# Four bias buffers, a later split of the narrow units, a residual added by TensorE, and key buffers at other places in the ring

### Which function is being tuned?

```python
h = rmsnorm_2(x, g_mix); proj = h @ w_in            # conv, MoBA, memory inputs and three gates of 1024
y_conv = c_b * causal_dwconv3(c_c * c_x, conv_w, conv_b)
y_moba = moba_attention(qh, kh, vh)
y_mem = memory_cross_attention(q_m, mem_n, w_mem_kv, memq_gain, memk_gain)
merged = (jax.nn.sigmoid(g1 + bg1) * (y_conv @ w_br_conv)
          + jax.nn.sigmoid(g2 + bg2) * (y_moba @ w_br_moba)
          + jax.nn.sigmoid(g3 + bg3) * (y_mem @ w_br_mem))
x = x + merged @ w_o
h2 = rmsnorm_2(x, g_ffn)
a, b = jnp.split(h2 @ w_up, 2, axis=-1)             # 2 x 2816 columns
a = causal_dwconv3(a, ffn_conv_w, ffn_conv_b)
x = x + (jax.nn.silu(a) * b) @ w_down
```

### What was edited?

The gates' bias rows get four buffers of 512 columns in place of two, and are loaded four ahead. Units from 58 on (of those that are split, 58 and 59) are split at most two ahead. The residual of the down projection enters the accumulation as a matmul with the identity, and VectorE does one addition in place of two. In the ring of loads, slot 6 joins at unit 22 (was 19), slot 4 at 27 (as before), slots 5 and 7 at 28 (was 27); the first load into slot 4 waits for the last MoBA scores, the first into slot 5 still for the last MoBA values.

```diff
--- before.py
+++ after.py
@@ -135,11 +135,13 @@
 
 SPLIT_AHEAD = 4
 
+NARROW_AHEAD, NARROW_UNIT = 2, 58
+
 HIDDEN_SLOTS = [9, 10, 11]
 
 EARLY_SLOTS = {4: 8, 5: 7}
 
-RING_GROWS = {19: (6,), 27: (4, 5, 7)}
+RING_GROWS = {22: (6,), 27: (4,), 28: (5, 7)}
 
 CORES = 8
 OWN = S // CORES
@@ -599,7 +601,8 @@
     for u in range(2, nu):
         if u in pl.direct:
             continue
-        at = max(p for p in range(u) if p not in pl.direct) if u <= o else o - 1 if u == o + 1 else o if u <= o + 4 else max(pl.w_prev[u] + 1, u - SPLIT_AHEAD)
+        at = max(p for p in range(u) if p not in pl.direct) if u <= o else o - 1 if u == o + 1 else o if u <= o + 4 else max(
+            pl.w_prev[u] + 1, u - (SPLIT_AHEAD if u - o < NARROW_UNIT else NARROW_AHEAD))
         spread_out = rq < u <= rq + 7
         for half in range(2):
             pl.split_at.setdefault(first_beat[at] + (half + 1 if spread_out else 0), []).append((u, half))
@@ -765,7 +768,7 @@
         u_row = part(68, 0, 512)
         cb_row = part(68, 512, 512)
         merged = gp
-        b_row = xo.rearrange("p (s n) -> p s n", s=2)
+        b_row = [xo[:, 0:512], xo[:, 512:1024], u_row, cb_row]
         tg = view(76, 4, "p (s n) -> p s n", s=2)
         own_hi = a_hi[:, 0:4].rearrange("p k n -> p (k n)")[:, 0:28 * OWN_W].rearrange("p (k n) -> p k n", n=OWN_W)
         own_lo = a_lo[:, 0:4].rearrange("p k n -> p (k n)")[:, 0:28 * OWN_W].rearrange("p (k n) -> p k n", n=OWN_W)
@@ -839,7 +842,7 @@
         own_in = sem("own_in")
         x1_saved = sem("x1_saved")
         own_rows_in = sem("own_rows_in")
-        brow_in = [sem(f"brow_in{i}") for i in range(2)]
+        brow_in = [sem(f"brow_in{i}") for i in range(4)]
 
         y_gained = sem("y_gained")
         mask_ready = sem("mask_ready")
@@ -1056,7 +1059,9 @@
 
                         sp.wait_ge(x1_saved, 16 * NT)
                         sp.wait_ge(normed, count["norm"][norm_all])
-                    elif r < 6 and p is None:
+                    elif r == 4 and p is None:
+                        sp.wait_ge(scores_ready, count["scores"][moba_last])
+                    elif r == 5 and p is None:
 
                         sp.wait_ge(values_ready, count["values"][moba_last])
                     elif r == 6 and p is None:
@@ -1173,11 +1178,16 @@
                     last = len(b["kts"]) - 1
                     if direct:
                         wv = raw_ring[pl.raw_slot[b["u"]]].rearrange("p h (k n) -> p h k n", k=2)
+                        residual = b["name"] == "DN" and b["first"]
+                        if residual:
+                            pe.matmul(bank[0:OWN, 0:n], ident[0:OWN, 0:OWN], x1o[0:OWN, n * b["c"]:n * b["c"] + n],
+                                      start=True, stop=False)
                         for i, (a, q) in enumerate(b["kts"]):
                             between(b, i, last + 1)
                             st = own_x2[:, a - OWN_H] if b["name"] == "UB" else own_act[:, b["g"] % 2, a]
                             mm = pe.matmul(bank[OWN * (i % 2):OWN * (i % 2) + OWN, 0:n], st, wv[:, q // 2, q % 2, 0:n],
-                                           start=b["first"] and i < 2, stop=b["last"] and i >= last - 1)
+                                           start=b["first"] and (i == 1 or i == 0 and not residual),
+                                           stop=b["last"] and i >= last - 1)
                         mm.then_inc(beat_done, 1)
                         return
                     wh, wl = hi_ring[pl.w_slot[b["u"]]], lo_ring[pl.w_slot[b["u"]]]
@@ -1663,8 +1673,8 @@
                 def load_bias(n):
 
                     c0 = D * gates[n]["gi"] + 512 * gates[n]["c"]
-                    act.dma_start(b_row[0:R, n % 2], t_in["b_gate_2"][c0:c0 + 512].rearrange(
-                        "(a d) -> a d", a=1).broadcast_to([R, 512])).then_inc(brow_in[n % 2], 16)
+                    act.dma_start(b_row[n % 4][0:R], t_in["b_gate_2"][c0:c0 + 512].rearrange(
+                        "(a d) -> a d", a=1).broadcast_to([R, 512])).then_inc(brow_in[n % 4], 16)
 
                 last_nsa = max(s["k"] for s in steps if s.get("fam") == "nsa")
                 for b in beats:
@@ -1745,8 +1755,8 @@
                             act.wait_ge(gate_biased, b["n_gate"] + 1)
                             t = tg[0:R, b["n_gate"] % 2]
                             done(A(t, t, ACT.Tanh, scale=0.5), evac_act, "e")
-                            if b["n_gate"] + 2 < len(gates):
-                                load_bias(b["n_gate"] + 2)
+                            if b["n_gate"] + 4 < len(gates):
+                                load_bias(b["n_gate"] + 4)
                         elif name == "DN":
 
                             wait_beat(act, b["b"])
@@ -1773,6 +1783,11 @@
                             else:
                                 m, rms = (R, ffn_rms) if name == "UA" else (P, packed_rms)
                                 done(A(row[0:m], pj[b["bank"]][0:m], ACT.Copy, scale=rms), evac_act, "e")
+                    if name == "Q" and b["last"]:
+
+                        for n, kind in ((2, "cu"), (3, "cb")):
+                            act.wait_ge(turned, count["turn"][max(s["k"] for s in steps if s["kind"] == kind)])
+                            load_bias(n)
                     for k in b["steps"]:
                         step(k)
                     if name == "RG" and b["last"] and b["j"] == 3:
@@ -2002,8 +2017,7 @@
                     elif name == "DN":
                         t = x1o[0:OWN, 512 * b["c"]:512 * b["c"] + 512]
                         dve.wait_ge(low_sum_ready, b["c"] + 1)
-                        link(V.tensor_tensor(t, t, sc[b["bank"]][0:OWN], ALU.add))
-                        e(V.tensor_tensor(t, t, tmp[0:OWN, b["c"]], ALU.add))
+                        e(V.tensor_tensor(t, tmp[0:OWN, b["c"]], sc[b["bank"]][0:OWN], ALU.add))
 
                 def bias_gate(b):
 
@@ -2011,10 +2025,10 @@
                     if b["n_gate"] >= 2:
                         p = [q["b"] for q in beats if q["name"] == "B" and 2 * q["i"] + q["c"] == b["n_gate"] - 2]
                         wait_evac(dve, p[0])
-                    dve.wait_ge(brow_in[b["n_gate"] % 2], 16 * (b["n_gate"] // 2 + 1))
+                    dve.wait_ge(brow_in[b["n_gate"] % 4], 16 * (b["n_gate"] // 4 + 1))
                     dve.wait_ge(mask_ready, 1)
                     done(V.tensor_tensor(tg[0:R, b["n_gate"] % 2], pj[b["bank"]][0:R],
-                                         b_row[0:R, b["n_gate"] % 2], ALU.add),
+                                         b_row[b["n_gate"] % 4][0:R], ALU.add),
                          gate_biased, "gb")
 
                 def convolve(dst, u, w, bias):
```

### What did one profiled run look like?

One profiled execution on the slowest core, in us unless ns is written; L12 is line 12 of the kernel. 1 busy time (PEld: TensorE's weight loads), 2 busy tenths in 40 slices (PEclk: granted clock), 3 DMA queues, 4 the chain that ended last, 5 costly groups with the idle time before them and its releaser, 6 DMA issues. The chain is left out here.

```text
span 735.3 us, 9746 instructions; the slowest of 8 cores (728.3 to 735.3 us)
## 1 busy us (share of the span) xinstructions
PE 646.7 (88%) x3421; PEld 473.2 (64%) x3421; DVE 475.0 (65%) x948; ACT 361.4 (49%) x630; POOL 28.5 (4%) x22
## 2 busy tenths in 40 slices
PE   0388898988999999999999999999879998999876
PEld 0266786766777877878888877787545555544432
DVE  2686683566765576546865468463998779765452
ACT  2675313171545545532255686344857667463331
POOL 0000020060000000000000230000000000000000
PEclk9988999998999999999999999999999999999989
DMA  9996753210010101011017546518783989989991
GB/s 238 344 336 222 218 184 114 90 50 34 1 58 1 58 1 58 1 58 58 5 73 257 181 163 204 230 58 299 266 294 117 344 262 328 354 266 345 338 352 70
DMA packets 22990, 127.38 MB, mean 173 GB/s; under 512 B 2944, under 2 KB 3200, under 8 KB 11424
## 3 DMA queue, kind: packets, MB, share of 16 engines
q1 hardware_dynamic: 19120, 115.56, 46.1%
q10 hardware_dynamic: 3536, 10.94, 4.7%
q0 software_dynamic: 288, 0.28, 0.1%
HBM read 123.36 MB, written 2.36 MB: 171 GB/s over the span
## 5 line engine op out<-in xcount | busy, mean ns | idle before, releaser
L1195 PE MATMUL pj<-w_hi,a_hi 128*128 128x512 f32 (+2 forms) x492 | 204.7, 416 | 9.5 <-DVE a_lo L1869 6.6
L1195 PE MATMUL pj<-w_hi,a_lo 128*128 128x512 f32 (+2 forms) x492 | 194.2, 395 | 0.0
L1195 PE MATMUL pj<-w_lo,a_hi 128*128 128x512 f32 (+2 forms) x492 | 193.4, 393 | 0.0
L913 DVE TENSOR_TENSOR w_lo<-raw,w_hi 128x1024 fp32r<-128x1024 f32 x72 | 86.9, 1239 | 65.4 <-ACT w_hi L1487 64.1
L1195 PEld LDWEIGHTS pj<-w_hi,a_hi 128*128 128x128 f32 (+1 forms) x492 | 91.9, 187 | 34.7 <-issue 11.7
L1195 PEld LDWEIGHTS pj<-w_hi,a_lo 128*128 128x128 f32 (+1 forms) x492 | 90.9, 185 | 24.4 <-issue 1.4
L1195 PEld LDWEIGHTS pj<-w_lo,a_hi 128*128 128x128 f32 (+1 forms) x492 | 91.8, 187 | 18.0 <-issue 1.4
L1487 ACT ACTIVATE w_hi<-raw 128x1024 fp32r<-128x1024 f32 x72 | 73.4, 1053 | 59.3 <-DMA raw<-in_weights 38.3
L1442 PE MATMUL po<-arena 128*128 128x64 f32 (+2 forms) x400 | 50.1, 268 | 11.3 <-DVE arena L2123 6.8
L1442 PEld LDWEIGHTS po<-arena 128*128 128x128 f32 (+1 forms) x400 | 46.0, 182 | 16.3 <-DVE arena L2123 11.4
L2047 DVE TENSOR_REDUCE nmax<-sc 128x1 f32<-128x512 f32 (+5 forms) x76 | 36.1, 504 | 26.1 <-PE sc L1290 22.9
(11 more groups left out here) (265 smaller groups left out, 886.6 us busy)
## 6 DMA issues: line engine op xcount, KB each, us to landing
raw<-in_weights SPq DMA_DIRECT2D x49, 1024.0 KB, 6.8
arena<-in_weights SPq DMA_DIRECT2D x48, 1024.0 KB, 12.7
arena<-in_ada_t SPq DMA_DIRECT2D x12, 1024.0 KB, 21.2
arena<-in_x ACTq DMA_DIRECT2D x4, 512.0 KB, 13.2
arena<-in_x ACTq DMA_DIRECT2D x1, 2048.0 KB, 12.3
x_rows<-arena ACTq DMA_DIRECT2D x4, 512.0 KB, 3.9
arena<-in_mem ACTq DMA_DIRECT2D x1, 1024.0 KB, 10.0
arena<-in_b_gate ACTq DMA_DIRECT2D x6, 136.0 KB
```

The lines of the kernel that those rows point to most:

```text
L913: return V.tensor_tensor(lo[:, z].rearrange("p k n -> p (k n)"), raw_ring[pl.raw_slot[u]][:, half], hi[:, z].rearrange("p k n -> p (k n)") ...
L1195: mm = pe.matmul(dst, st[x], mv[y], start=b["first"] and i == 0 and z == 0, stop=b["last"] and i == last and z == 2)
```

### How long did it take before?

| | us |
|---|---|
| median of 3 runs | 738.16 (737.49 to 784.45) |
| the profiled execution | 737.1 |
| its span on the slowest core | 735.3 |
| spans of the eight cores | 728.3 to 735.3 |
| PE busy | 646.7 (88%) |
| DVE busy | 475.0 (65%) |
| ACT busy | 361.4 (49%) |
| DMA moved | 127.38 MB, mean 173 GB/s |

### What did the forecast say?

TensorE was taken to set the pace in the last 225 us, with the DMA engines full from 660 to 720. Terms: 4.5 + 0.9 + 0.5 = 5.9 us gained, so 732.3 us, range 727.5 to 738.

### Faster or slower?

The edit saved 0.71% of the run time.

Over 10 runs each, the changed kernel takes 732.0 us (730.14 to 734.74) and the kernel before 737.6 us (734.52 to 738.9, and one disturbed run of 784.45 that the comparison leaves out). The ratio is 0.9929, 95% interval 0.991 to 0.9949: 5.2 us less, with 3.8 to 6.6 us inside the interval. The profiled execution took 730.35 us, its slowest core 728.5 us.

What follows compares the result with a forecast made beforehand.

Steps and rivals of the forecast that it cites:

- The main step: Before the narrow units, ScalarE copies the panel ahead of its load wait: first narrow matmul about 3.5 us earlier.
- the clock: At the narrow units, without TensorE's pause about 1 us of slow clock goes as well.
- The end of the kernel: One VectorE addition of 0.68 us goes for each half, in series: 1.4 us less, 0.9 us net.
- The price of the two identity matmuls: In the down projection, two new matmuls with the identity cost TensorE about 0.5 us.
- The ring: In the load queue, waiting for scores and taking two buffers one unit later refills earlier: 0.5 us gain.
- The bias rows: At the gates, the bias rows show no wait to remove: 0 us.
- The rival of the forecast: In the in-order load queue, moved buffers free later, full-stretch weights some 5 us late: about 742 us; no separate chance.

Runs made afterwards that it cites:

- both split at 56: The changed kernel with unit 59 split one unit earlier, in unit 56's turn beside unit 58; median 729.28 us, ratio 0.9865 to the kernel before.

### Why was the prediction right, and which terms were not?

The kernel went from 737.6 to 732.0 us, where 732.3 us was forecast. The main step held: the copy that TensorE waited for now comes ahead of the rounding. The terms were off in both directions, and those that are shown add up to 4.1 us where the forecast had 5.9 us, so the closeness of the total is partly luck.

The main cause of the gain is ScalarE's order of work before the narrow up-projection units (58 and 59). It works through its instructions in order, and the kernel before made it wait 5.4 us for a weight load, and round both units, ahead of the copy that TensorE's next transposes needed. Its lines on the slowest core:

```profile
701.37 0.40 PE L1195 MATMUL pj<-a_hi,a_lo 128*68 128x512 f32 x1
...
703.36 2.00 ACT L1487 ACTIVATE w_hi<-raw 128x1024 fp32r<-128x1024 f32 x2 [5.40 <-DMA raw<-in_weights]
...
706.26 2.00 ACT L1487 ACTIVATE a_hi<-arena 128x1024 fp32r<-128x1024 f32 x2 [0.90 <-DMA arena<-in_weights]
...
708.17 0.67 ACT L1775 ACTIVATE arena<-pj,small 68x512 f32<-68x512 f32 x1
```

The panel was ready at 701.77 and copied at 708.17. Only 1.6 us of this delay are the wait for the first load; 4.8 us are the two roundings with a second, shorter wait between them. So TensorE stood still for 2.6 to 4.5 us on every core, 3.7 us in the mean. With the split two units ahead that wait is zero on all eight cores; with the split four ahead put back alone into the changed kernel it is 3.7 us again, and the stretch from the first direct panel (a UB unit, which is not split) to the end of the narrow units takes 73.3 us in place of 70.1 us. The Trainium skill, "PSUM — Partial Sum Buffer", section "Engine vs sequencer instructions", calls the queues of ScalarE and VectorE strict FIFO. The trace agrees: in the kernel before the copy starts at 708.17, after both roundings, though the last matmul of its panel had started at 701.37.

The forecast gave this step 3.5 us for the earlier start of the narrow units and 1 us for the clock, 4.5 us in all. Measured by the timelines, the first narrow matmul comes 4.9 us earlier and the narrow units take 2.1 us longer with the late split alone, 2.8 us in all; the mean span of the eight cores fell by 2.0 us, give or take 0.9. This is the term that was mis-sized. What failed is that it looked at ScalarE's order and not at VectorE's: splitting later also puts unit 59's low part (2.36 us) behind the convolution of the fifth group (0.98 us and 1.78 us of VectorE). In the changed kernel TensorE waits 1.8 to 2.7 us for it, 2.4 us in the mean. The clock, which was to give back 1 us, costs time in place of that: on six of the eight cores the matmuls then start 0.43 us apart for a while, and not 0.23 us. With unit 59's split one unit earlier that wait is at most 0.1 us, no core shows the slow pace in these units, they take 5.43 us in place of 9.06 us, and the own part is 3.2 us shorter than in the changed kernel. So the change gave back 3.2 us of what it could have gained. The 1 us for the clock is there only then: 5.43 us against a mean of 6.45 us in the five kernels with the old split.

The end of the kernel: 1.4 us less were forecast for the two VectorE additions of 0.68 us, and the time from the start of the last group of down-projection matmuls to the end fell from 7.43 to 6.08 us, 1.35 us less. That term was right. The price of the two identity matmuls was not. They were put at 0.5 us together, with no row to price them; alone in one half of the output rows each takes 1.00 us, 2.0 us together. The Trainium skill, "FP8 and Floating Point Precision", section "TensorE Precision Notes", gives a true FP32 matmul four passes. The trace agrees: the matmuls of the rounded halves, with the same 512 columns, start 0.23 us apart, and four times that is 0.92 us. Of the 2.0 us nothing is visible from the first direct panel to the first narrow unit, where they run (66.15 us with this edit alone, 66.1 to 66.9 us in kernels with the old split): TensorE waited 1.4 us less for a late load further on. The net gain of this part is thus 0.75 to 1.35 us, as up to 0.6 us of the cost may be hidden in the scatter; the mean span fell by 1.0 us, give or take 0.9.

The ring was put at 0.5 us. Its wait of 13.1 us did go, and the bytes moved from 500 to 600 us stayed the same (25.6 MB before, 25.5 MB with the ring's edit alone). From 660 us on the DMA engines are full and set when a unit lands, so an earlier refill of some buffers isn't seen at the end. No gain is shown for it: the mean span fell by 0.5 us, give or take 0.7. The bias rows were put at zero, as no engine waited for them. With four buffers alone the mean span fell by 0.8 us, give or take 0.9, and the weights of the output projection landed about 4 us earlier, so zero is not shown either. The rival of the forecast, late weights by the ring's new order and 742 us, didn't occur: the first narrow unit's load landed 192.4 to 193.1 us into the own part in the four kernels with the new order, and 192.5 to 193.9 us in the four with the old one.

The terms that the timelines show sum to 2.8 + 1.35 = 4.1 us, inside the interval of 3.8 to 6.6 us. The profiled execution of the kernel before was also 0.6 to 1.3 us longer than all others in the stretch up to the first direct panel. No edit reaches that stretch in two of those others, so most of it is scatter; the bias rows may have a part in the rest. Up to 1 us of the gain is thus not assigned.

### What carries over to other kernels?

When a wait for a load sits in an in-order engine, look at what stands behind it in that engine's program: here moving the waiting instructions gained 2.8 us, and removing a 13.1 us wait of the load queue gained nothing that shows, as the DMA engines were full later on. Before moving it, follow it through every engine that has a part in it; here the same step back put VectorE's half of the work behind a convolution and cost about half of the gain again (2.8 us left of 6.3 us for the stretch). A matmul put on TensorE to relieve the end can be free if TensorE waits for a load later on, even where it costs more than expected.

### What did the runs show of the hardware?

An FP32 matmul of 512 columns with 64 output rows takes 1.00 us from start to start when it stands alone, from the identity matmul to the next one (659.64 to 660.64). Each such matmul stands as two records. Eight records of FP32 matmuls with 512 columns that alternate between the two halves of the output rows, four matmuls, take 1.94 us together and not 4 us; the halves overlap.

After a pause of about 2 us TensorE's clock can fall, and it can do so after TensorE has started again. In the late split alone, on the slowest core, it started again after a pause of 2.27 us with matmuls about 0.23 us apart, then the pace went to 0.43 us, that of 1.2 GHz. Over the 16 cores of the profiles of this kernel and the changed one the pauses are 1.8 to 2.7 us. On ten cores the pace fell, at the first to the seventh start after the pause; on six it didn't fall in that unit, the pauses being 1.84 to 2.66 us. The length of the pause alone thus doesn't tell. The Trainium skill, "TensorE: Matmul & The Clock Gate", section "What's actually happening", has these two states, 1.2 and 2.4 GHz, set by how busy the array was. The trace agrees with two levels: the starts are 0.23 or 0.43 us apart, apart from the first one behind a switch of unit and single values where the clock changed. Where two units followed each other 0.33 us from start to start (707.86 and 708.19 with both split at 56), no fall came.

On ScalarE's queue, the last two bias rows of 136 KB were requested while 1 MB weight loads were under way on another queue. In the four kernels that requested them over 30 us earlier, the weight units around them (31 of the own part) landed about 4 us sooner. The rate was the same, 331 and 330 GB/s over the 25 us around it on the slowest cores of the kernel before and of the bias rows alone. What makes the difference is not shown.
